# Norm gains taken into the weights at their split, and the last projection's sample rows in fp32 column tiles

**Profile.** How to read it: one execution, slowest core, us unless ns; L and a number is a source line. 1 busy time by engine, 2 the same in 40 slices (tenths; PEclk the granted TensorE clock), 3 DMA queues, 4 the chain that set the end, 5 groups by cost and what they waited for, 6 DMA issues and landing times.

```text
span 792.6 us, 13550 instructions
## 1 busy us (share of the span) xinstructions
PE 752.5 (95%) x4687; PEld 619.3 (78%) x4687; DVE 428.8 (54%) x1096; ACT 329.0 (42%) x864; POOL 163.8 (21%) x199
## 2 busy tenths in 40 slices
PE   5899999999999999999898999999999999989996
PEld 3788888888888887688797799986767677656785
DVE  5646675757575757632644221185665656656222
ACT  7443444444444344425844333243443433445111
POOL 4412020211111110003046435232111111100000
PEclk9999999999999999999999999999999999998998
DMA  7440413122222213063141513220110020110311
GB/s 222 136 136 12 131 30 114 57 85 61 79 61 80 84 60 109 27 218 114 53 143 46 167 45 116 72 69 24 40 54 1 26 81 28 54 53 1 114 54 60
DMA packets 68282, 61.82 MB, mean 78 GB/s; under 512 B 7336, under 2 KB 55232, under 8 KB 68224
## 3 DMA queue, kind: packets, MB, share of 16 engines
q1 hardware_dynamic: 68224, 61.07, 24.5%
HBM read 50.88 MB, written 10.17 MB: 77 GB/s over the span
## 4 chain that ended last, share of the span: by engine, by line
PE 83%; DVE 7%; ACT 5%; POOL 2%; issue 2%; DMA 1%; SPq 0%; POOLq 0%; ACTq 0%; DVEq 0%
PE bank L461 16%; PE bank L463 15%; PE bank L462 15%; PE bank L755 3%; PE bank L789 3%; PE bank L765 3%; PE bank L1113 2%; PE bank L1114 2%; PE bank L1115 2%; PE bank L1097 2%; PE bank L1069 2%; PE bank L799 2%; PE bank L801 2%; PE bank L800 2%; PE bank L667 2%
## 5 line engine op out<-in xcount | busy, mean ns | idle before, releaser
L461 PE MATMUL bank<-whi,hthi 128*128 128x384 f32 (+1 forms) x296 | 107.0, 362 | 0.9 <-POOL wlo L1607 0.2
L462 PE MATMUL bank<-wlo,hthi 128*128 128x384 f32 (+1 forms) x296 | 102.4, 346 | 0.0
L463 PE MATMUL bank<-whi,htlo 128*128 128x384 f32 (+1 forms) x296 | 102.3, 346 | 0.0
L1200 ACT ACTIVATE whi<-raw 128x1024 fp32r<-128x1024 f32 (+3 forms) x84 | 82.4, 1004 | 19.9 <-PE bank L801 15.6
L1676 POOL TENSOR_TENSOR rstd<-msq,neg_half 128x4 f32<-128x4 f32 x32 | 39.4, 1230 | 219.1 <-DVE msq L1868 219.1
L461 PE MATMUL bank<-hthi,whi 128*128 128x272 f32 x256 | 75.2, 294 | 0.0
L1850 DVE TENSOR_TENSOR wlo<-raw,whi 128x1024 fp32r<-128x1024 f32 (+1 forms) x56 | 66.4, 1192 | 13.8 <-ACT whi L1200 13.5
L463 PE MATMUL bank<-hthi,wlo 128*128 128x272 f32 x256 | 73.6, 287 | 0.0
L462 PE MATMUL bank<-htlo,whi 128*128 128x272 f32 x256 | 73.5, 287 | 0.0
L1767 POOL TENSOR_TENSOR rstd<-msq,neg_half 128x2 f32<-128x2 f32 (+1 forms) x44 | 36.8, 837 | 153.3 <-DVE msq L2109 153.3
L1607 POOL TENSOR_TENSOR wlo<-raw,whi 128x1024 fp32r<-128x1024 f32 (+3 forms) x24 | 48.4, 2025 | 94.4 <-ACT whi L1200 94.2
(11 more groups left out here) (215 smaller groups left out, 1712.0 us busy)
## 6 DMA issues: line engine op xcount, KB each, us to landing
raw<-in_w_in_a SPq DMA_DIRECT2D x64, 256.0 KB, 3.6
raw<-in_w_in_b SPq DMA_DIRECT2D x24, 256.0 KB, 3.2
raw<-in_w_o_a SPq DMA_DIRECT2D x16, 256.0 KB, 2.9
raw<-in_w_kv_b SPq DMA_DIRECT2D x16, 256.0 KB, 3.0
raw<-in_w_o_b SPq DMA_DIRECT2D x16, 256.0 KB, 2.7
raw<-in_w_q_b SPq DMA_DIRECT2D x16, 192.0 KB, 2.4
x_in<-in_x_prompt SPq DMA_DIRECT2D x4, 512.0 KB, 5.1
out<-qkn SPq DMA_DIRECT2D x8, 256.0 KB, 2.4
```

What stands on the lines that cost most here:

```text
L461: eng.matmul(dst, st[0], mv[0], start=(k == 0), stop=False)
L462: eng.matmul(dst, st[0], mv[1], start=False, stop=False)
L463: mm = eng.matmul(dst, st[1], mv[0], start=False, stop=(k == n - 1))
L1200: nc.scalar.activation(whi[slot][:, c], raw[:, c], ACT.Copy).then_inc(s_hi, 1)
```

**Timings so far.**

| what | before |
|---|---|
| time, median of 3 | 795.4 us (793.78 to 795.87) |
| profiled execution, its own time | 794.44 us |
| its span | 792.6 us |
| busy: TensorE (PE), VectorE (DVE), ScalarE (ACT), GpSimd (POOL) | 752.5, 428.8, 329.0, 163.8 us |
| PE busy from 0 to 40 us | 27.0 of 40 us |
| PE busy from 370 to 430 us | 54.0 of 60 us |
| PE busy from 740 to 780 us | 40.0 of 40 us |
| granted clock at 410 to 430, 710 to 720, over all | 0.91, 0.66, 0.99 |
| `lo` parts of weights on GpSimd (L1607) | 24 pieces, 2025 ns each |
| `lo` parts of weights on VectorE (L1850) | 56 pieces, 1192 ns each |

**Reference program.**

```python
def rms_norm(x, g):
    return x * lax.rsqrt(jnp.mean(x * x, -1, keepdims=True) + EPS) * g

def gated_out(o, gate, w_o):
    return (jax.nn.silu(gate) * o) @ w_o

# layer A (stick-breaking attention)
q, k, v, gate = jnp.split(rms_norm(x, g_pre_a) @ w_in_a, 4, axis=-1)
x = x + gated_out(sb_attend(...), gate, w_o_a)
# between the layers: latent and rotary key
a = rms_norm(x, g_kv) @ w_kv_a                 # 1024 -> 512 + 64
# layer B (latent attention)
proj = rms_norm(x, g_pre_b) @ w_in_b           # 1024 -> 512 query part + 1024 gate
x = x + gated_out(mla_attend(...), gate, w_o_b)
y = rms_norm(x, g_final)
```

**Change tried.** The gains are multiplied into the weights when these are split (one column of gains for each 128 rows of weight, so that a piece of 1024 columns takes two operations of 512). The turned rows are then copied four blocks at a time without a gain, and once between the layers, since the latent and the queries now read the same `ht`. All `lo` parts of weights up to the gate's are made by VectorE; GpSimd keeps those of the first group of layer B's heads. In the last projection, all tiles' first halves come before the second halves, and the sample rows are multiplied in plain fp32 straight from `raw`: four products of 128 columns side by side for each 128 rows of weight, each into its own 32 partitions. The first half of that (`U`) stands in the last attention step, the second between the halves. The sample rows' sum of squares is folded over the four partition groups by a small matmul with a 0/1 matrix.

```diff
 LAST_D = [("P", TT),
-          ("S", 0), ("R", 0), ("H", 0), ("W", 0), ("S", 1), ...
+          ("S", 0), ("R", 0), ("H", 0), ("S", 1), ...
+          ... ("O", 0), ("S", 3), ("R", 3), ("E", 1), ("H", 3), ("T", 2), ("U", 0),
...
+          ... ("S", 8), ("R", 8), ("W", 0), ("F", 3), ("T", 7), ("H", 6), ("F", 4),
           ("F", 5), ("T", 8), ("E", 6), ("F", 6), ("O", 2)]
+def gain_row(g):
+    if not isinstance(g, int) or g < NP:
+        return 0, 512
+    if G_LAT <= g <= G_GATE + 1:
+        return (1, LA) if g == G_LAT else (1, LB) if g == G_KPE else (2, 512)
+    return None
...
# ScalarE, split of a piece
+                if gain_row(g):
+                    for hi, _, w, scale in row_tiles(g, j, slot, cols):
+                        last = nc.scalar.activation(hi, w, ACT.Copy, scale=scale)
+                    last.then_inc(s_hi, 1)
+                    return
# ScalarE, turned rows between the layers (those of layer A likewise)
-                    for k in range(KD // 2):
-                        K = j * KD // 2 + k
-                        src = bank[4 + 2 * (i % 2) + j][:, k * P:k * P + n]
-                        for m, dst in ((1, gt[0]), (2, ht[0])):
-                            last = nc.scalar.activation(dst[:, K * TOK + t * P:K * TOK + t * P + n], src, ACT.Copy,
-                                                        scale=g_col[:, m, K:K + 1])
-                    last.then_inc(s_ct_hi, 1)
+                    nc.scalar.activation(half_turned(ht[0], j, t, n), blocks(bank[4 + 2 * (i % 2) + j], n),
+                                         ACT.Copy).then_inc(s_ct_hi, 1)
# VectorE, split of a piece, and where the pieces stand that were GpSimd's
+                if gain_row(g):
+                    for hi, lo, w, scale in row_tiles(g, j, slot, cols):
+                        last = v.scalar_tensor_tensor(out=lo, in0=w, scalar=scale, in1=hi.bitcast(F32), op0=ALU.mult,
+                                                      op1=ALU.subtract)
...
                 if i:
                     x2_lo(i - 1)
+                if i < PIECES:
+                    split_late(G_LAT, i)
             x2_lo(TT - 1)
+            for j in range(PIECES):
+                split_late(G_KPE, j)
...
                 rotate(kpe[:, t, :], t, i).then_inc(s_kper, 1)
                 if i:
                     lat_lo(i - 1)
+                if i > 1:
+                    split_late(G_QA, i - 2)
# TensorE, last projection
+            def last_sample(nh):
+                for j in range(PIECES):
+                    pe.wait_ge(s_raw[j], raw_count(G_OB + nh))
+                pe.wait_ge(s_xev2, CD * MP)
+                pe.wait_ge(s_od2, 3 * (MP - 1) + 1)
+                for k in range(KD):
+                    for j in range(4):
+                        mm = pe.matmul(XB[j * SMP:(j + 1) * SMP, nh * P:(nh + 1) * P], sg[:, k, SEQ:TOK],
+                                       raw[:, k * 512 + j * P:k * 512 + (j + 1) * P], start=(k == 0), stop=(k == KD - 1),
+                                       skip_group_check=True)
+                mm.then_inc(s_ys_prod, 1)
...
-            for t in range(TT):
-                for nh in range(2):
-                    n = 2 * t + nh
-                    if begun(n - 3):
-                        pe.wait_ge(s_ysum, n - 3)
-                    for k in range(KD - 1 if n < 3 else 0, KD):
-                        mm = last_product(t, nh, k)
-                    mm.then_inc(s_yprod, 1)
+            for t in range(3):
+                last_product(t, 0, KD - 1).then_inc(s_yprod, 1)
+            for k in range(KD):
+                mm = last_product(3, 0, k)
+            mm.then_inc(s_yprod, 1)
+            pe.wait_ge(s_ys_sum, 1)
+            last_sample(1)
+            weights(G_OB + 1)
+            for t in range(NT):
+                pe.wait_ge(s_ysum, t + 1)
+                for k in range(KD):
+                    mm = last_product(t, 1, k)
+                mm.then_inc(s_yprod, 1)
```

More of the change, by code:

```diff
@@ L233, in build @@
         row_r = keep("row_r", [P, 3, TT])
+        end_ms = keep("end_ms", [P, 8])
+        half_ms, smp_ss, smp_ms, smp_r = end_ms[:, 0:NT], end_ms[:, 4:5], end_ms[:, 5:6], end_ms[:, 6:7]
         neg_max = keep("neg_max", [P, 2])
@@ L317, in build @@
         dump2, o = alias("dump2", [P, D], o)
+        top = arena // 32 * 32
+        same = alias("same", [P, P], top - 512)[0]
+        ys = alias("ys", [P, 2, P], top - 1536)[0]
+        g_ys = alias("g_ys", [P, 2, P], top - 2560)[0]
         bank = [ctx.enter_context(nc.psum_tensor(f"bank{b}", [P, 512], F32)) for b in range(8)]
@@ L422, in build @@
         s_negmax = sem("s_negmax")
+        s_same = sem("s_same")
+        s_ys_d = sem("s_ys_d")
+        s_ys_prod = sem("s_ys_prod")
+        s_ys_sum = sem("s_ys_sum")
+        s_ys_ss = sem("s_ys_ss")
+        s_ys_fold = sem("s_ys_fold")
+        s_ys_ms = sem("s_ys_ms")
+        s_ys_r = sem("s_ys_r")
+        s_ys_n = sem("s_ys_n")
+        s_half_ss = sem("s_half_ss")
+        s_half_ms = sem("s_half_ms")
         s_row_ms = sem("s_row_ms")
@@ L453, in acol, with row_tiles @@
             return t[:, k * width + tile * P:k * width + tile * P + P]
+        def row_tiles(g, j, slot, cols):
+            m, n = gain_row(g)
+            for K in range(j * KD // PIECES, (j + 1) * KD // PIECES):
+                c = slice(K * n, (K + 1) * n)
+                yield whi[slot][:, c], wlo[slot][:, c], raw[:, c], g_col[:, m, K:K + 1]
         def three(eng, dst, pairs, ready=None):
@@ L629, in _ @@
                 sp.dma_start(ko_[0, r0:r0 + n, :], kpe[0:n, t, 0:ROPE]).then_inc(s_latout, 16)
-            for g in range(G_GATE, G_OB + 2):
+            for g in range(G_GATE, G_OB + 1):
                 load_late(g)
@@ L634, in _ @@
             sp.dma_start(g_fin[:, :], a["g_final"].rearrange("(a n) -> a n", a=1).to_broadcast([P, D])).then_inc(s_gfin, 16)
+            g_by_group = a["g_final"].rearrange("(a h j c) -> a h j c", a=1, h=2, j=4)
+            for j in range(4):
+                r = slice(j * SMP, (j + 1) * SMP)
+                sp.dma_start(g_ys[r, :, :], g_by_group[:, :, j, :].to_broadcast([SMP, 2, P])).then_inc(s_ys_d, 16)
+                sp.dma_start(ys[r, :, :], scratch[SEQ:TOK, :].rearrange("t (h j c) -> t h j c", h=2, j=4)[:, :, j, :]
+                             ).then_inc(s_ys_d, 16)
+            sp.wait_ge(s_ys_prod, 1)
+            load_late(G_OB + 1)
             sp.wait_ge(s_score2, UA * MP)
             sp.wait_ge(s_latout, 32 * TT)
-            for t in range(TT):
[L638 to L645, removed]
+            for t in range(NT):
+                sp.dma_start(x2e[:, t, :], scratch[t * P:(t + 1) * P, :]).then_inc(s_x2in[t], 16)
+            y_by_group = y_s[0].rearrange("t (h j c) -> t h j c", h=2, j=4)
+            sp.wait_ge(s_ys_n, 1)
+            for j in range(4):
+                sp.dma_start(y_by_group[:, :, j, :], ys[j * SMP:(j + 1) * SMP, :, :]).then_inc(s_yout, 16)
+            for t in range(NT):
+                for nh in range(2):
+                    c = slice(nh * 512, (nh + 1) * 512)
+                    sp.wait_ge(s_yn, 2 * t + nh + 1)
+                    sp.dma_start(y_p[0, t * P:(t + 1) * P, c], x2e[:, t, c]).then_inc(s_yout, 16)
+            sp.wait_ge(s_yout, 16 * (4 + 2 * NT))
         @block.tensor
@@ L860, in _ @@
             turn_x(1)
-            pe.wait_ge(s_hs, 1)
+            pe.wait_ge(s_hs, 2)
             pe.wait_ge(s_pad, 6)
@@ L926, in lat_a @@
                 three(pe, LAB[i % 3][:, 0:LA], [
-                    ([acol(gt[m], k, ORDER[i]) for m in range(2)], [wcol(G_LAT, m, k, 0, LA, LA) for m in range(2)])
+                    ([acol(ht[m], k, ORDER[i]) for m in range(2)], [wcol(G_LAT, m, k, 0, LA, LA) for m in range(2)])
                     for k in range(KD)], piece(G_LAT) if i == 0 else None).then_inc(s_lata, 1)
@@ L936, in lat_b @@
                 three(pe, bank[3 + 3 * (i % 2)][:, 0:LB], [
-                    ([acol(gt[m], k, ORDER[i]) for m in range(2)], [wcol(G_KPE, m, k, 0, LB, LB) for m in range(2)])
+                    ([acol(ht[m], k, ORDER[i]) for m in range(2)], [wcol(G_KPE, m, k, 0, LB, LB) for m in range(2)])
                     for k in range(KD)], piece(G_KPE) if i == 0 else None).then_inc(s_latm, 1)
@@ L1101, in last_product @@
             def last_product(t, nh, k):
-                if t < 2:
+                if nh == 0:
                     pe.wait_ge(s_go_hi, k + 1)
                     pe.wait_ge(s_go_lo, k + 1)
-                    piece(G_OB + nh)(k)
-                if t == 0 and k == 0:
+                if t == 0 and nh == 0:
+                    piece(G_OB)(k)
+                if t == 0 and nh == 0 and k == 0:
                     pe.wait_ge(s_act2, CD * MP)
                     pe.wait_ge(s_dve2, CD * MP)
-                b = bank[(2 * t + nh) % 4][:, :]
+                b = bank[t][:, :]
                 st = [acol(ghi, k, t), acol(glo, k, t)]
@@ L1131, in step_d @@
                         elif what in "EF":
```

(184 more changed lines are left out.)

27 lines of the change are left out of this document (1 added, 26 removed), and 10 rows, old and new, of the table LAST_D.

**After the run.** Faster: a run takes 1.5% less time than it did.

The changed kernel takes 783.16 us (782.29 to 784.09), against 795.06 us for the kernel before beside it: a ratio of 0.9852, with a 95% interval of 0.9833 to 0.9871. That is 11.9 us less (10.3 to 13.3 us by the interval), where 19.5 us was forecast. The profiled execution took 783.65 us and its span is 781.8 us.

A forecast was written before the change was run, and what follows sets the result against it. TensorE, busy 752.5 of 792.6 us, was taken as the bound. Gains of 14 (product exchange) + 0.5 (tail) + 3 (between layers) + 2 (start) = 19.5 us gave 776 us, 769 to 783 in 8 of 10 cases.

The forecast's parts named there:

- the price of a product: Last projection, sample tile: 48 products removed at 394 to 402 ns each, about 19.1 us.
- The fp32 products: Last projection: 64 fp32 products of 128 columns as replacement, two halves of 32 calls, about 5.1 us.
- the exchange: Last projection: 48 sample-tile products replaced by 64 fp32 products of 128 columns, leaving a gain of 14 us.
- The tail after the last product: Kernel's end (addition, squares, norm, store): squares work on half a row less, a gain of about 0.5 us.
- 2 us at the start: Start: VectorE's sixteen gain operations (4.13 us) become four larger ones, but it gets more first weights; gain 2 us.
- 3 us between the layers: Between the layers: 3 us given back of the 7.5 us that TensorE waited in four places.
- the wait for `xn`: Between the layers: ScalarE's sixteen gain copies per tile caused it; two copies replace them, within the 3 us given back.
- the counter-case of the prediction: VectorE's added weight pieces hold up latent statistics, queries, last softmax; some 20 us new TensorE waits, 797 us; slower: 0.03.

**Why the prediction was right in direction and 7 us too low.**

The main cause of the measured outcome is work taken off TensorE, the engine that bounds the kernel: the sample rows' 48 products of 512 columns gave way to 64 fp32 products of 128 columns. With the last projection's part of the change alone the kernel took 785.54 us, by its ratio to the kernel before 10.3 us less; from the last attention product to the last product of the projection its trace has 37.06 us where 45.90 us were. The other part, the gains taken into the weights, won 1.7 us when it was built alone (793.30 us).

**The step that failed: the price of a product.** The prediction said that the 48 products "go, at 394 to 402 ns each: about 19.1 us". This multiplied by a mean duration, while the products that replace them were priced by the time that a whole group took. Consecutive products overlap; the changed kernel's own timeline shows it around the second group of fp32 products:

```profile
750.05 0.39 PE L1152 MATMUL bank<-whi,ghi 128*128 128x512 f32 x1
750.28 0.39 PE L1153 MATMUL bank<-wlo,ghi 128*128 128x512 f32 x1
750.51 0.39 PE L1154 MATMUL bank<-whi,glo 128*128 128x512 f32 x1
750.83 1.96 PE L1164 MATMUL bank<-raw,sg 128*32 128x128 f32 x64
752.71 0.50 PE L1152 MATMUL bank<-whi,ghi 128*128 128x512 f32 x1
```

A product lasts 0.39 us and the next starts 0.23 us later, so 48 of them take 48 x 0.232 = 11.1 us, not 19. Adding 48 such products to the changed kernel lengthened the stretch that holds them by 11.1 us in its trace. The Trainium skill ("TensorE: Matmul & The Clock Gate", "Back-to-back issue gap") says that the spacing of matmuls sets sustained throughput; for 512 columns it gives about 131 ns in a stream of weight loads and matmuls and about 216 ns as the isolated gap. The trace's 0.23 us agrees that the spacing counts; it lies near the second figure and far from the first. The rows of the trace before, from 720 to 793 us, could have told it: three groups, each busy for some 31 us, add up to 92 us within 73 us of window.

**The fp32 products** were priced at 5.1 us by scaling the three products per 128 rows of weight that layer A has to four. Four took no longer than three: a group of 32 calls takes 1.89 us on the chain, like the group of 24 calls with 1.88 us. Two groups cost 3.8 us. So the exchange wins 11.1 - 3.8 = 7.3 us, where 14 was forecast. The tail after the last product, put at 0.5 us, went from 6.47 to 6.36 us.

**What was not in the sum, in the last attention step.** That step took in one fp32 group (1.9 us) and yet went from 41.78 to 40.61 us, so some 3.1 us were won there; without them the forecast would have been further off. Pieces of weight that had stood between the softmax's operations moved behind it; a wait of 0.99 us for the scaled probabilities went, and the granted clock from 710 to 720 us is 1.00, where it was 0.66. With two pieces put back the wait came back (0.96 us), the step took 1.6 us more, and the clock stayed at 1.00. The other half of the 3.1 us may be the clock of the execution that was traced: with the gains' part alone, where the step's code is that of the kernel before, it took 40.19 us at 0.84 instead of 41.78 us at 0.66. That the clock fell because of that wait is not shown: of three traces with the wait it fell in two (0.66 and 0.84), in one it stayed at 1.00; in the four without the wait it stayed at 1.00. Against this, one of the moved pieces now stands ahead of the split of the seventh gated output (`ghi`, `glo`) on ScalarE and VectorE, and TensorE, idle for 0.33 us at that place before, idles for 1.32 us. In the changed kernel, ScalarE's two rows and then VectorE's:

```profile
731.53 1.05 ACT L1274 ACTIVATE whi<-raw 128x1024 fp32r<-128x1024 f32 x1
...
732.75 0.63 ACT L1619 ACTIVATE ghi<-sg 128x512 fp32r<-128x512 f32 x1
```

```profile
732.68 1.23 DVE L1902 TENSOR_TENSOR wlo<-raw,whi 128x1024 fp32r<-128x1024 f32 x1 [0.53 <-ACT whi L1274]
733.83 0.69 DVE L2272 TENSOR_TENSOR glo<-sg,ghi 128x512 fp32r<-128x512 f32 x1
```

The first product with that output starts at 734.61 us, behind this `glo`. This last point was read from the trace and not tried.

**The gains' part: each gain was there, and was given back.** The forecast was 2 us at the start and 3 us between the layers.

- At the start the traces show 3.2 us (43.49 to 40.28 us) where neither had a fall of the granted clock, and 1.9 us between the two kernels with one part each (44.91 us with the projection's part, 42.99 us with the gains' part), where it was 0.89 from 25 to 40 us. The size was right. Four VectorE operations take 2.6 us where sixteen took 4.13 us, 1.5 us of it. The rest was not in the sum: before, the chain ran through GpSimd's list, its pieces of weight among it, to the row statistics; now it runs through the transfer of a tile of rows. In the chain of the kernel before, then of the changed kernel, then of the changed kernel with two pieces put back:

```profile
25.75 0.57 POOL row_r L1625
```

```profile
16.52 5.87 DMA x_in<-in_x_prompt
```

```profile
16.39 7.44 DMA x_in<-in_x_prompt
```

  That transfer took 7.02 to 7.44 us in all four other traces with the gains' part, and they reached layer A's second sample group at 42.22 to 44.01 us. So the 3.2 us are the favourable end.
- Layer A was left out of the sum, as TensorE waited for almost nothing there (3.5 us in four rows from 40 to 320 us, none of them for a split). But the chain that ended last ran through its splits. In the kernel before, by time, between two products:

```profile
129.01 1.05 ACT whi L1200
...
130.09 1.24 DVE wlo L1850
...
131.46 0.41 PE bank L461
```

  With the gain, a piece takes 1.43 us on ScalarE and 1.49 us on VectorE, where it took 1.05 and 1.22 us. TensorE then waits six times for `wlo` (the `lo` part of weights), 3.4 us in all and up to 0.6 us at a time, and six steps take 221.42 instead of 219.14 us. With layer A's weights split in one operation again, without the gain, the six steps took 219.15 us and the kernel 781.14 us. The Trainium skill ("VectorE: DVE Perf Modes", "The TRN2 errata") says that VectorE and ScalarE pay a fixed cost for each instruction on SBUF operands; the trace agrees in so far as two halves take 1.36 and 1.22 times as long as the whole; the operation changed too, and no run here parts the two.
- Between the layers, the wait for `xn` went as forecast: the stretch from layer A's last sample group to the end of the turning of `xn`, at a like clock (0.89 from 315 to 330 us), went from 134.79 us with the projection's part alone to 132.36 us with the gains' part alone. The stretch behind it lost 1.7 us at a like clock: 302.0 and 302.2 us with the code before, 303.7 to 303.9 us in three traces with the gains' part, each with 0.83 or 0.84 in one slice of 10 us between 420 and 440 us. In two traces with the gains' part in which the clock did not fall there it took 302.1 us; the code before has no trace without the fall. The loss comes with the new wait of 2.9 us for the queries' weights: VectorE does their `lo` parts after the latent's norms, and TensorE gets there first. That is the counter-case of the prediction, in small.

So the gains' part came to 1.7 us where 5 was forecast, and the projection's part to 10.3 us where 14.5 was forecast; in the traces that is 7.3 us of exchange and the 3.1 us of the last step, which the sum did not have, less 0.3 us.

**What to carry to other kernels.**

Price work that is taken off a pipelined engine by the distance between starts in the timeline, or by a stretch divided by its count, never by the mean duration of one instruction; where the busy times of overlapping groups add up to more than the window, the mean is not a cost. An engine that never waits may still stand at the end of a chain with no slack: before operations on that chain are split in two, look whether the chain of waits runs through them, not whether a wait is listed. Where two parts of a change can be built apart, one run of each tells what the sum hides.

**What the runs showed of the hardware.**

Four fp32 products of 128 columns side by side, each into its own 32 partitions, took no longer than three: 1.89 us for 32 calls and 1.88 us for 24.

The place at which the granted clock falls differs between executions of the same code. From 25 to 40 us the changed kernel shows 1.00, and the changed kernel with 48 more products at its end, the same there, 0.89. From 315 to 330 us the kernel before shows 1.00 and the kernel with the projection's part alone, the same there, 0.89; from layer A's last sample group to the end of the turning it took 1.0 us more. With the gains' part, the next stretch took 302.1 us without a fall and 303.7 to 303.9 us with one. So two traces are compared by stretches at a like clock.

The transfer of one tile of rows near the start took 5.87 us in the trace of the changed kernel and 7.02 to 7.44 us in four traces of its variants.
